# A hybrid attention and expert-choice layer on one core: the last expert's down weights by column quarters, 64-row scatter products, rotary scores as stacked fp32r halves

**Trace summary.** How to read it: one execution, slowest core, us unless ns; L and a number is a source line. 1 busy time by engine, 2 the same in 40 slices (tenths; PEclk the granted TensorE clock), 3 DMA queues, 4 the chain that set the end, 5 groups by cost and what they waited for, 6 DMA issues and landing times.

```text
span 1729.1 us, 18592 instructions
## 1 busy us (share of the span) xinstructions
PE 1655.6 (96%) x7790; PEld 921.5 (53%) x7790; DVE 494.9 (29%) x728; ACT 352.8 (20%) x552; POOL 23.4 (1%) x23
## 2 busy tenths in 40 slices
PE   8999999999999999998999999899999999998997
PEld 7888887788886787774333333233332333332322
DVE  3433324633874432223112012021120120111202
ACT  5422223623354522221000000000000000000000
POOL 1100000000000000000010000000000000000000
PEclk9999999999999999999999999999999999999999
DMA  9432332223310433247999999999999999999996
GB/s 302 119 98 88 96 97 64 72 85 98 98 49 1 148 145 138 82 195 304 428 427 414 429 428 428 429 428 428 428 429 428 428 429 428 429 428 429 428 427 271
DMA packets 88677, 479.77 MB, mean 277 GB/s; under 512 B 20112, under 2 KB 32528, under 8 KB 64048
## 3 DMA queue, kind: packets, MB, share of 16 engines
q1 hardware_dynamic: 87552, 476.24, 68.2%
q0 software_dynamic: 1072, 2.77, 0.7%
HBM read 473.86 MB, written 6.03 MB: 278 GB/s over the span
## 4 chain that ended last, share of the span: by engine, by line
PE 77%; DMA 17%; DVE 3%; ACT 1%; issue 1%; SPq 0%; DVEq 0%; ACTq 0%
PE ps L1463 18%; PE ps L1248 11%; PE ps L1250 11%; PE ps L1249 11%; DMA ring<-w_gate 9%; PE ps L1446 7%; PE ps L1433 7%; DMA ring<-w_up 7%; PE ps L1296 2%; PE ps L1314 2%; PE ps L1411 2%; DMA ring<-w_down 1%; PE ps L1336 1%; PE ps L1324 1%; DVE y L1159 1%
## 5 line engine op out<-in xcount | busy, mean ns | idle before, releaser
L1463 PE MATMUL ps<-ring,xeT 128*64 128x512 f32 x1968 | 441.6, 596 | 30.9 <-DMA ring<-w_up 23.6
L1463 PEld LDWEIGHTS ps<-ring,xeT 128*64 128x64 f32 x1968 | 134.3, 137 | 329.9 <-issue 269.4
L1446 PE MATMUL ps<-ring,hidT 128*64 128x512 f32 x1008 | 221.3, 594 | 3.1 <-DMA ring<-w_down 2.4
L1248 PE MATMUL ps<-w_hi,actT_hi 128*128 128x512 f32 x512 | 200.2, 391 | 1.5 <-DVE w_lo L903 1.4
L1250 PE MATMUL ps<-w_hi,actT_lo 128*128 128x512 f32 x512 | 199.3, 389 | 0.0
L1249 PE MATMUL ps<-w_lo,actT_hi 128*128 128x512 f32 x512 | 199.2, 389 | 0.0
L903 DVE TENSOR_TENSOR w_lo<-w_raw,w_hi 128x2048 fp32r<-128x2048 f32 (+1 forms) x56 | 126.2, 2254 | 214.0 <-ACT w_hi L694 214.0
L1159 DVE TENSOR_TENSOR y<-y,ps 128x1024 f32<-128x1024 f32 x64 | 78.1, 1221 | 365.5 <-PE ps L1433 365.5
L1446 PEld LDWEIGHTS ps<-ring,hidT 128*64 128x64 f32 x1008 | 70.4, 137 | 143.3 <-issue 132.8
L694 ACT ACTIVATE w_hi<-w_raw 128x2048 fp32r<-128x2048 f32 (+1 forms) x57 | 106.5, 1868 | 197.0 <-PE ps L1250 192.2
L1433 PE MATMUL ps<-ye,gT 128*128 128x512 f32 x256 | 125.1, 615 | 0.7 <-ACT ye L873 0.7
(11 more groups left out here) (213 smaller groups left out, 1454.4 us busy)
## 6 DMA issues: line engine op xcount, KB each, us to landing
ring<-w_gate SPq DMA_DIRECT2D x63, 2048.0 KB, 21.3
ring<-w_down SPq DMA_DIRECT2D x63, 2048.0 KB, 23.7
ring<-w_up SPq DMA_DIRECT2D x60, 2048.0 KB, 21.3
w_raw<-w_in SPq DMA_DIRECT2D x31, 1024.0 KB, 5.3
w_raw<-w_out SPq DMA_DIRECT2D x16, 1024.0 KB, 5.1
extra<-w_up SPq DMA_DIRECT2D x4, 2048.0 KB, 12.3
w_raw<-w_kv_up SPq DMA_DIRECT2D x16, 256.0 KB, 3.9
w_raw<-w_q_up SPq DMA_DIRECT2D x12, 256.0 KB, 4.3
```

Of the source, the lines that this page charges most:

```text
L1248: pe.matmul(out, a_hi, hi[:, k, :], start=kk == 0, stop=False)
L1446: mm = pe.matmul(ps[64 * n:64 * n + 64, 2 + h, :], hidT[:, 2 * (a % 2) + k, 64 * (a // 2):64 * (a // 2) + 64], w[:, k, 1024 * h + 512 * n: ...
L1463: mm = pe.matmul(ps[64 * half:64 * half + 64, m // 4, :], xeT[:, b, c, 64 * n:64 * n + 64], w[:, c, 512 * half:512 * half + 512], start=m ...
```

**Timings so far.**

| what | value |
|---|---|
| median of three runs | 1731.77 us |
| the profiled execution: its time / its span | 1731.1 us / 1729.1 us |
| TensorE busy | 1655.6 us (96%), 7790 products |
| VectorE / ScalarE busy | 494.9 us (29%) / 352.8 us (20%) |
| DMA | 479.77 MB, mean 277 GB/s; 427 to 429 GB/s in nearly every slice from the 20th to the 39th of 40 |
| scatter products (L1433) | 256 instructions, 125.1 us busy |
| TensorE clock granted | full speed in all 40 slices |

**Task.**

```python
q_pe = rope_2d(rmsnorm(q[..., NOPE_DIM:], mla_qr_norm), tabs)       # 64 columns per head
k_pe = rope_2d(rmsnorm(k_pe, mla_kr_norm), tabs)                    # 64 columns, shared by 8 heads
q_mla = jnp.concatenate([q_nope, q_pe], axis=-1)                    # 128 + 64
k_mla = jnp.concatenate([k_nope, jnp.broadcast_to(k_pe[:, :, None, :], ...)], axis=-1)
out_mla = dense_bidirectional_attention(q_mla, k_mla, v_mla)
...
gates, idx = lax.top_k(aff.T, cap)                                  # 32 tokens of 256 for each of 16 experts
xe = h[idx]
hid = jax.nn.silu(jnp.einsum('ecd,edf->ecf', xe, w_gate)) * jnp.einsum('ecd,edf->ecf', xe, w_up)
ye = jnp.einsum('ecf,efd->ecd', hid, w_down) * gates[..., None]     # w_down[e]: 1024 x 2048
y = jnp.zeros_like(h).at[idx.reshape(-1)].add(ye.reshape(-1, D))
return h + y
```

**Modification.** Three edits. (1) Rotary scores: `qpeT` holds the high halves of the rotary queries on partitions 0 to 63 and the low halves on 64 to 127; `kpe_twice` holds the high halves of the keys twice, `kpe_low` their low halves above zeros; a rotary score becomes two fp32r products over 128 rows instead of one float32 product over 64. ScalarE and VectorE write the halves where each wrote half of the plain copies. (2) Scatter: `ye` and `gT` are ordered by request, then expert, so each request's scatter product has only its own 64 rows; ScalarE takes request 0 out of PSUM and VectorE request 1. (3) The last expert's down weights come as four column quarters (rows of 512 columns, 2 KB each, in place of two whole neighbouring rows, 16 KB), the last quarter in two halves; after each quarter `ye`'s 512 columns leave PSUM, and its two scatter rounds, additions and stores follow.

```diff
     bias = [at(f"na_bias{i}", [P, 2, ROWS, GRID_W], R0 + 24 * KB + 2 * KB * i) for i in range(2)]
-    kpeT = at("k_peT", [ROPE, 512], R0 + 28 * KB)
+    kpe_twice = at("k_pe_twice", [P, 512], R0 + 28 * KB, F32R)
+    kpe_low = at("k_pe_low", [P, 512], R0 + 24 * KB, F32R)
...
     v_mla = at("v_mla", [P, NT, 1024], X0 + 32 * KB)
-    qpeT = at("q_peT", [ROPE, HEADS, 512], X0 + 48 * KB)
+    qpeT = at("q_peT", [P, HEADS, 512], X0 + 48 * KB, F32R)
...
     gT = ex("gT", [P, NREQ, 2, P])
-    gate1h = ex("gate1h", [P, NREQ, 2, 2, NREQ, SLOTS])
+    gate1h = ex("gate1h", [P, NREQ, 2, NREQ, 2, SLOTS])
...
                   dst=dst, head=0, gain=gain, gsize=512, stage=stage_q)
-        chunk("norm", w_in_v[:, :, 4096:4160], ROPE, actT, KD, dst=kpeT, gain=None, gsize=ROPE, rope=1,
+        chunk("norm", w_in_v[:, :, 4096:4160], ROPE, actT, KD, dst=kpe_twice, gain=None, gsize=ROPE, rope=1,
...
         turns = []
-        def turn(nb, split, src, dst, gain=None, rows=P):
-            turns.append(dict(nb=nb, split=split, src=src, dst=dst, gain=gain, rows=rows, banks=[4, 5, 6, 7]))
+        def turn(nb, split, src, dst, gain=None, rows=P, again=None):
+            turns.append(dict(nb=nb, split=split, src=src, dst=dst, gain=gain, rows=rows, banks=[4, 5, 6, 7],
+                              again=again))
...
             if ch["cols"] == ROPE:
-                ch["turns"] = [turn(1, False, [lambda t, s=stg: s[:, t, 0:ROPE]], [kpeT[:, :]], None, ROPE)]
+                ch["turns"] = [turn(1, True, [lambda t, s=stg: s[:, t, 0:ROPE]], [(kpe_twice[0:ROPE, :], kpe_low[0:ROPE, :])],
+                                    None, ROPE, kpe_twice[ROPE:P, :])]
             elif ch["gsize"] == ROPE:
-                ch["turns"] = [turn(4, False, [cols_of(stg, 4 * i + b, ROPE) for b in range(4)],
-                                    [qpeT[:, 4 * i + b, :] for b in range(4)], None, ROPE) for i in range(2)]
+                ch["turns"] = [turn(4, True, [cols_of(stg, 4 * i + b, ROPE) for b in range(4)],
+                                    [(qpeT[0:ROPE, 4 * i + b, :], qpeT[ROPE:P, 4 * i + b, :]) for b in range(4)],
+                                    None, ROPE) for i in range(2)]
...
                 w = (w_gate, w_up, w_down)[i // 4]
+                if isinstance(e, int) and e == EXPERTS - 1 and i >= 8:
+                    load_last(e, i - 8, dst, landed)
+                    return
                 src = w[e].rearrange("(q p c) n -> q p (c n)", q=4, p=P)[i % 4]
                 sp.dma_start(dst[:, :], src).then_inc(landed, 16)
+            def load_last(e, q, dst, landed):
+                src = w_down[e].rearrange("(k p) (q n) -> q p k n", p=P, q=4)[q]
+                dst = dst[:, :].rearrange("p (k n) -> p k n", n=512)
+                if q < 3:
+                    sp.dma_start(dst, src).then_inc(landed, 16)
+                    return
+                sp.dma_start(dst[:, 0:4], src[:, 0:4]).then_inc(landed, 16)
+                sp.dma_start(dst[:, 4:8], src[:, 4:8]).then_inc(last_landed, 16)
...
             load_expert(1)
-            with sp.Fori(2, EXPERTS) as e:
+            with sp.Fori(2, EXPERTS - 1) as e:
                 load_expert(e)
+            load_expert(EXPERTS - 1)
...
                                b.rearrange("q h r c -> q (h r) c")).then_inc(bias_saved, 16)
+            pool.wait_ge(bias_used, NU)
+            pool.memset(kpe_low[ROPE:P, :].bitcast(F32), 0.0).then_inc(rope_padded, 1)
...
                         g = 1.0 if tn["gain"] is None else tn["gain"][b]
+                        if tn["again"] is not None:
+                            act.activation(tn["again"], ps[0:tn["rows"], tn["banks"][b], :], ACT.Copy, scale=g)
...
                     act.wait_ge(scattered, 8 * k)
+                if not more:
+                    for q in range(4):
+                        act.wait_ge(piece_used, 12 * e + 9 + q)
+                        for n in range(2):
+                            last = act.activation(ye[32 * i:32 * i + 32, 512 * q + 256 * n:512 * q + 256 * n + 256],
+                                                  ps[64 * n:64 * n + 32, 2 + q % 2, 0:256], ACT.Copy)
+                        last.then_inc(ye_first, 1)
+                    return
                 act.wait_ge(piece_used, 12 * e + 12)
                 for h in range(2):
                     for n in range(2):
                         q = 2 * h + n
-                        act.activation(ye[64 * i:64 * i + 64, 512 * q:512 * q + 512], ps[64 * n:64 * n + 64, 2 + h, :],
-                                       ACT.Copy).then_inc(ye_ready, 1)
+                        act.activation(ye[32 * i:32 * i + 32, 512 * q:512 * q + 512], ps[64 * n:64 * n + 32, 2 + h, :],
+                                       ACT.Copy).then_inc(ye_first, 1)
...
                         hi, lo = tn["dst"][b]
-                        dve.scalar_tensor_tensor(lo, src, tn["gain"][b], hi.bitcast(F32), ALU.mult, ALU.subtract)\
+                        g = 1.0 if tn["gain"] is None else tn["gain"][b]
+                        dve.scalar_tensor_tensor(lo, src, g, hi.bitcast(F32), ALU.mult, ALU.subtract)\
...
                             e = bass.ds(2 * k + i, 1)
-                            last = dve.tensor_scalar(gate1h[:, g, j, i, g, :], cc("iota"), code[:, j, g, e],
+                            last = dve.tensor_scalar(gate1h[:, g, j, g, i, :], cc("iota"), code[:, j, g, e],
...
                     take_xeT(e + 1)
+                    if not first and i == 0:
+                        dve.wait_ge(scattered, 4 * e)
+                    dve.wait_ge(piece_used, 12 * e + 12)
+                    for q in range(4):
+                        h, n = q // 2, q % 2
+                        dve.tensor_copy(ye[64 + 32 * i:96 + 32 * i, 512 * q:512 * q + 512],
+                                        ps[64 * n + 32:64 * n + 64, 2 + h, :]).then_inc(ye_second, 1)
+                    return
+                take_last(e, 0)
+                take_last(e, 1)
+                add_rounds(0)
+                take_last(e, 2)
+                add_rounds(1)
+                add_rounds(2)
+                take_last(e, 3)
+                add_rounds(3)
+            def add_rounds(q):
+                add_round(PAIRS - 1, 2 * q)
+                add_round(PAIRS - 1, 2 * q + 1)
+            def take_last(e, q):
+                dve.wait_ge(piece_used, 12 * e + 9 + q)
+                for n in range(2):
+                    last = dve.tensor_copy(ye[96:128, 512 * q + 256 * n:512 * q + 256 * n + 256],
+                                           ps[64 * n + 32:64 * n + 64, 2 + q % 2, 0:256])
+                last.then_inc(ye_second, 1)
...
             expert(PAIRS - 1, 1, more=False)
-            for r in range(8):
-                add_round(PAIRS - 1, r)
...
                     do_turn(mix_turns[0])
-                    attend(NU, lambda h: [qnT[:, h], qpeT[:, h]], lambda h: [knT[:, h], kpeT], v_mla, q["c"])
+                    pe.wait_ge(rope_padded, 1)
+                    attend(NU, lambda h: [qnT[:, h], qpeT[:, h], qpeT[:, h]],
+                           lambda h: [knT[:, h], kpe_twice, kpe_low], v_mla, q["c"])
...
                 for g in range(NREQ):
-                    mm = pe.matmul(ps[:, 4 + 2 * j + g, :], gT[:, g, j, :], ye[:, 512 * q:512 * q + 512],
+                    rows = slice(64 * g, 64 * g + 64)
+                    mm = pe.matmul(ps[:, 4 + 2 * j + g, :], gT[rows, g, j, :], ye[rows, 512 * q:512 * q + 512],
...
                 if a == 0 and not first:
-                    pe.wait_ge(ye_ready, 4 * e)
+                    pe.wait_ge(ye_first, 4 * e)
+                    pe.wait_ge(ye_second, 4 * e)
...
                             mm = pe.transpose(ps[:, 6, P * (2 * g + j):P * (2 * g + j) + P],
-                                              gate1h[:, g, j, :, :, :].rearrange("p i r s -> p (i r s)"), ident)
+                                              gate1h[:, g, j, :, :, :].rearrange("p r i s -> p (r i s)"), ident)
...
                 pe.wait_ge(hidT_ready, e + 1)
-                for m in range(8, 12):
-                    down(e, m, first)
-                if not more:
-                    for q in range(4):
-                        last_rounds(q)
+                if more:
+                    for m in range(8, 12):
+                        down(e, m, first)
+                    return
+                pe.wait_ge(ye_first, 4 * e)
+                pe.wait_ge(ye_second, 4 * e)
+                last_quarter(0, 0, 8)
+                last_quarter(1, 0, 8)
+                last_rounds(0)
+                last_quarter(2, 0, 8)
+                last_rounds(1)
+                last_quarter(3, 0, 4)
+                last_rounds(2)
+                last_quarter(3, 4, 8)
+                last_rounds(3)
+            def last_quarter(q, k0, k1):
+                e = EXPERTS - 1
+                w = place(e, 8 + q)[0][:, :].rearrange("p (k n) -> p k n", n=512)
+                if k0 == 0:
```

(36 more changed lines are left out.)

**Effect.** Faster: a run takes 1.5% less time than it did.

| | before | after |
|---|---|---|
| median of four runs | 1731.53 us (1730.25 to 1732.08) | 1705.0 us (1704.8 to 1706.77) |
| ratio of the runs | | 0.9851, 95% interval 0.9839 to 0.9862 |
| span of the profiled execution | 1729.1 us | 1705.0 us |

The kernel is 26.5 us faster by the medians. From the page after: engines, DMA, and the scatter group.

What follows compares the result with a forecast made beforehand. TensorE was taken to bound MLA attention and DMA the expert loop. MLA's 14 us less about 1 for copies, plus the tail's 13 less 3 for 2 KB runs (10), gave 1708 us, range 1700 to 1717.

Steps and rivals of the forecast that it cites:

- MLA is bound by TensorE, and the rotary products cost more than the streaming of their columns: MLA attention: TensorE limits, DMA idles; rotary products cost 21 us, more than their passes, with a gap at each row-size change.
- MLA's size, 14 us: MLA attention: 64 fp32r products costing about 7 us replace rotary products costing 21 us, so MLA falls by 14 us.
- The extra copies of halves, 1 us: MLA attention: the extra copies of high and low halves take back about 1 us of the saving.
- What MLA saves reaches the end: After MLA: nothing is DMA-bound until the expert weights, whose loads start earlier by as much, so the saving reaches the end.
- Cheaper scatter rounds in the loop give nothing: Expert loop: DMA is the limit (share 1.01, 428 GB/s), so cheaper scatter rounds there give about nothing.
- The tail, 13 us less: From last landing to end: 23.0 us, 14.0 of them scatter, shrink to 9 to 10 us, 13 less.
- The 2 KB runs, 3 us: Last 8 MB of weights: shorter 2 KB runs slow the transfers; 5 us by the early rate, taken as 3 us.
- The strongest way to slower: Float32/fp32r changes cost like row-size changes, MLA gives nothing, 2 KB runs halve the rate; near 1738 us, slower 0.02.

**Why the prediction was right.**

The forecast was 1708 us (1700 to 1717) and the kernel took 1705.0 us, down from 1731.53. The main cause is in MLA attention: with the rotary scores alone changed the kernel took 16.2 us less (1714.47 against 1730.71), and with everything but them only 7.0 us less (1723.75). Of the 16.2 us, 11.15 come from removing the change between products over 64 and over 128 rows, which costs 0.18 us each time here: with the float32 operands only padded by zeros to 128 rows the kernel took 1719.56 us.

**MLA is bound by TensorE, and the rotary products cost more than the streaming of their columns: right.** From the first MLA score to the last TensorE waits for no other engine, before and with the rotary scores alone changed. Before, a unit (one head of one request) takes 545.67 - 541.88 = 3.79 us:

```profile
541.88 0.60 PE L1314 MATMUL ps<-k_nopeT,q_nopeT 128*128 128x256 f32 x2
...
545.67 0.60 PE L1314 MATMUL ps<-k_nopeT,q_nopeT 128*128 128x256 f32 x2
```

The loads of weights show why (timeline of the loads: start, duration, what, idle time before):

```profile
541.77 0.30 PEld L1314 LDWEIGHTS ps<-k_nopeT,q_nopeT 128*128 128x128 f32 x2
542.41 0.29 PEld L1314 LDWEIGHTS ps<-k_peT,q_peT 64*128 64x128 f32 x2 [0.33 <-issue]
543.03 0.30 PEld L1314 LDWEIGHTS ps<-k_nopeT,q_nopeT 128*128 128x128 f32 x2 [0.33 <-issue]
543.66 0.29 PEld L1314 LDWEIGHTS ps<-k_peT,q_peT 64*128 64x128 f32 x2 [0.33 <-issue]
544.29 0.42 PEld L1324 LDWEIGHTS ps<-const,probs 128*128 128x128 f32 x4 [0.33 <-ACT probs L759]
```

At each of the four changes between 64 and 128 rows the load starts only after an idle time of 0.33 us, and the products start 0.62 us apart. With the same float32 operands padded by zeros to 128 rows, the loads run under the products, which start 0.43 us apart:

```profile
540.71 0.41 PEld L1319 LDWEIGHTS ps<-k_peT,q_peT 128*128 128x128 f32 x2
541.14 0.41 PEld L1319 LDWEIGHTS ps<-k_nopeT,q_nopeT 128*128 128x128 f32 x2
```

The unit falls to 3.06 us, so a change of row size costs (3.79 - 3.06) / 4 = 0.18 us, about the 0.19 us of one load that is no longer hidden; 11.15 us of the kernel's time were that. The Trainium skill ("TensorEngine Tiling (Array Packing)", Key Properties) states that changing the tiling mode, not just the tile, drains TensorE. The traces agree in that loads no longer run under products where 64*128 and 128*128 alternate; the 0.18 us are this case's own. The fp32r halves then bring the unit to 539.15 - 536.48 = 2.67 us: two fp32r products cost about 0.2 us less than one float32 product (two of these per unit: (3.06 - 2.67) / 2), so one of them about (0.43 - 0.2) / 2 = 0.12 us. From the timeline after:

```profile
536.48 0.60 PE L1380 MATMUL ps<-k_nopeT,q_nopeT 128*128 128x256 f32 x2
536.73 0.47 PE L1380 MATMUL ps<-k_pe_twice,q_peT 128*128 128x256 f32 x1
537.04 0.28 PE L1380 MATMUL ps<-k_pe_low,q_peT 128*128 128x256 f32 x1
...
539.15 0.38 PE L1380 MATMUL ps<-k_nopeT,q_nopeT 128*128 128x256 f32 x1
```

**MLA's size, 14 us: too small.** A unit became 1.12 us shorter, which is 17.9 us for 16 units, and the kernel took 16.2 us less. The step took the neighbourhood attention as MLA without rotary scores. Its score products start over 33.7 us, and with 7 us for the fp32r products 41 us were forecast for MLA; measured were 561.7 - 524.0 = 37.7 us, of which the shared part is 37.7 less 64 fp32r products of about 0.12 us, 30 us. By this subtraction the neighbourhood attention spends over 3 us of its own that MLA does not have; 1.1 us of that are waits of TensorE for ScalarE's probabilities, and the rest is not shown.

**The extra copies of halves, 1 us: not found.** With the rotary scores alone changed, which takes the same copies, MLA's first score product starts at 522.5 us, before at 522.6. In the profile of the whole change it starts at 523.7 us, but for another reason. The first line is from the whole change, the second from the rotary scores alone (start, duration, what, idle time before):

```profile
428.71 3.08 PE L1362 MATMUL ps<-const,stage_q 128*128 128x128 f32 x16 [0.56 <-DVE stage_q L1008]
429.02 1.94 PE L1307 MATMUL ps<-const,stage_q 128*128 128x128 f32 x16 [0.55 <-DVE stage_q L981]
```

These sixteen transposes lie ahead of the copies. In the whole change they ran while TensorE's granted clock was at half, its lower level (0.50 from 430 to 432 us); with the rotary scores alone it was 1.00 there, though TensorE had waited just as long before.

**What MLA saves reaches the end: right.** With the rotary scores alone the first expert starts 16.4 us earlier (783.75 against 800.19 us), and from there to the last landing it takes 905.75 us (905.86 before). The 1.6 us between 16.4 and the 18.1 us by which its gather products start earlier were lost to half clock in that profile.

**Cheaper scatter rounds in the loop give nothing: nearly right.** A round fell from 1.91 to 1.06 us, since its two halves of the array run side by side. With the rotary scores new and the last weights still in row pieces, the stretch from the first expert to the last landing is 905.75 us with full scatter products and 904.6 us with halved ones, 1.1 us less. The place can be seen: in all three kernels with full scatter products one window of 5 us early in the loop moves only 305 to 311 GB/s in place of 428 (308 before, from 945 to 950 us), an estimated 1.4 us, and its slice of the page (the 22nd of 40) 412 to 414; in the three with halved ones that slice moves 427 or 428. A cause that fits, though no run singles it out: a piece of weights (3.58 us of products) with a full round takes TensorE 5.5 us, with a halved one 4.64, while 2 MB at 428 GB/s land every 4.9 us, so that TensorE falls behind the transfers only with full rounds and gives its buffers back late.

**The tail, 13 us less: too large; this is the step that failed.** It counted from the last landing, as if TensorE stood ready there, and forecast 9 to 10 us for what remains, 13 us less than the 23.05 before. After the change the last half quarter lands at 1691.0 us, but a quarter's products and its two scatter rounds take 3.6 + 1.9 = 5.5 us in place of the 3.7 us of a piece, and from 1679.8 us to 1696.6 us TensorE never waits. At the last landing it has only just begun the first half of the last quarter and still has 1.9 + 1.9 us to do ahead of the second. The tail is therefore 14.0 us, 9.05 less than before: 3.7 us of this backlog, and 10.3 us from the start of the second half's products (1694.7 us), near what was forecast. The quarters are what shortens it: with row pieces and the halved scatter products it took 22.0 us, since VectorE's four copies (0.69 us) and eight additions (1.23 us) then stand in a row behind the last piece; that kernel took 1711.16 us, 6.2 us more than the whole change (5.7 us by the ratios to the kernel before).

**The 2 KB runs, 3 us: right, but by choice of the number.** The first 40 us, full of such runs, moved 338 GB/s at full share; over the last 8 MB that gives 5 us, and the forecast took 3 without working it out. From the first expert to the last landing the whole change takes 1691.0 - 783.5 = 907.5 us against 904.6 us with row pieces of 16 KB runs, 2.9 us more.

**The strongest way to slower, that a change between float32 and fp32r costs what the change of row size did and 2 KB runs halve the rate, did not occur.** After the change products of float32 and fp32r alternate, and the loads between them show no idle time; the transfers with 2 KB runs lost a tenth of the rate, not half.

The two sizes that missed, 3 us too little in MLA (13 net against 16.2) and 4 us too much in the tail, nearly cancelled in the sum, so that 1708 lies so near to 1705.0 us is in part luck. What stays open: whether the rounds of the third quarter put behind the last half would shorten the tail; that was not tried.

**What to carry to other kernels.**

In a stretch that TensorE bounds, look at the idle time before weight loads where products over 64 and over 128 rows alternate; padding the short operand to 128 rows with zeros adds no product and removed 0.18 us per change here, and fp32r products with the high and low halves stacked into the padding shorten it further (0.43 to about 0.24 us per rotary score product here). Where work is cut into pieces to follow arriving data, add up the engine's whole work per piece, what is newly interleaved included: if that exceeds the time between landings, the tail counts from the engine's backlog and not from the last landing. A stage that is bound by transfers hides an engine's savings (scatter lost 54 us of TensorE time and gained about 1 us) until the transfers end.

**What the hardware showed that was not expected.**

Zero rows were worth it: doubling the rows of half the score products made the kernel 11.15 us faster. And the cost of short runs was smaller than the first 40 us before (338 GB/s at full share) had suggested: one stretch after, with 2 KB runs (window, length, busy per engine, TensorE clock, DMA share, GB/s), still moves 387 GB/s where 16 KB runs moved 428:

```profile
1670.00:1680.00 10.00, 7.75 (x56) 3.85 (x54) 2.14 (x4) 1.94 (x4) 0.00 (x0) 1.00 1.05 387
```
